# A 31-tap depthwise convolution: four channel chunks moved to plain fp32 pieces of 32x32 on TensorE, and the scaling of the memory rows moved from VectorE to ScalarE

**Trace summary.** How to read it: one execution, slowest core, us unless ns; L and a number is a source line. 1 busy time by engine, 2 the same in 40 slices (tenths; PEclk the granted TensorE clock), 3 DMA queues, 4 the chain that set the end, 5 groups by cost and what they waited for, 6 DMA issues and landing times.

```text
span 2613.6 us, 31291 instructions
## 1 busy us (share of the span) xinstructions
PE 2587.4 (99%) x12277; PEld 2134.0 (82%) x12277; DVE 988.7 (38%) x1343; ACT 916.8 (35%) x1260; POOL 1203.9 (46%) x618
## 2 busy tenths in 40 slices
PE   8999999999999999999999999999999999999999
PEld 7887888888888778888888888888888876888887
DVE  7987444122243444441122563311113244421213
ACT  4446343222233464432222413322223246422223
POOL 4656444444444554444444444444444456444442
PEclk9999999999999999999999999999999999999999
DMA  5453512333232214222332333232323332333331
GB/s 167 130 177 97 177 61 93 97 100 97 94 98 90 99 56 153 67 88 97 107 97 87 102 97 97 89 105 89 105 90 104 97 102 65 95 97 98 97 98 60
DMA packets 171582, 262.42 MB, mean 100 GB/s; under 512 B 16434, under 2 KB 80362, under 8 KB 170426
## 3 DMA queue, kind: packets, MB, share of 16 engines
q1 hardware_dynamic: 161162, 236.34, 28.2%
q10 hardware_dynamic: 10288, 24.26, 2.6%
HBM read 254.17 MB, written 11.61 MB: 102 GB/s over the span
## 4 chain that ended last, share of the span: by engine, by line
PE 95%; DVE 2%; ACT 1%; issue 1%; POOL 1%; DMA 0%; ACTq 0%; SPq 0%; DVEq 0%
PE ps L940 83%; PE ps L1044 3%; PE ps L966 2%; PE ps L1063 1%; PE ps L1200 1%; PE ps L1159 1%; PE ps L1135 1%; PE ps L1185 1%; PE ps L1106 0%; ACT prob L1680 0%; POOL w_lo L747 0%; ACT w_hi L1290 0%; DVE h_lo L1776 0%; PE ps L1089 0%; ACT pt L1691 0%
## 5 line engine op out<-in xcount | busy, mean ns | idle before, releaser
L747 POOL TENSOR_TENSOR w_lo<-stage,w_hi 128x1024 fp32r<-128x1024 f32 x444 | 1074.9, 2429 | 1265.1 <-ACT w_hi L1290 1265.0
L1290 ACT ACTIVATE w_hi<-stage 128x1024 fp32r<-128x1024 f32 x444 | 462.9, 1055 | 1098.9 <-PE ps L940 1069.3
L940 PE MATMUL ps<-h_hi,w_hi 128*128 128x512 f32 x1848 | 720.8, 390 | 0.0
L940 PE MATMUL ps<-h_hi,w_lo 128*128 128x512 f32 x1848 | 719.3, 389 | 0.0
L940 PE MATMUL ps<-h_lo,w_hi 128*128 128x512 f32 x1848 | 719.2, 389 | 0.0
L940 PEld LDWEIGHTS ps<-h_hi,w_hi 128*128 128x128 f32 x1848 | 347.2, 188 | 72.4 <-issue 0.5
L940 PEld LDWEIGHTS ps<-h_lo,w_hi 128*128 128x128 f32 x1848 | 347.2, 188 | 72.4 <-issue 0.5
L940 PEld LDWEIGHTS ps<-h_hi,w_lo 128*128 128x128 f32 x1848 | 347.0, 188 | 72.2
L940 PE MATMUL ps<-mid_hi,w_hi 128*128 128x512 f32 x976 | 379.7, 389 | 0.0
L940 PE MATMUL ps<-mid_lo,w_hi 128*128 128x512 f32 x976 | 379.7, 389 | 0.0
L940 PE MATMUL ps<-mid_hi,w_lo 128*128 128x512 f32 x976 | 379.7, 389 | 0.0
(11 more groups left out here) (267 smaller groups left out, 2597.2 us busy)
## 6 DMA issues: line engine op xcount, KB each, us to landing
stage<-in_ff_w SPq DMA_DIRECT2D x256, 256.0 KB, 2.9
stage<-in_ffn_w_gate SPq DMA_DIRECT2D x88, 256.0 KB, 2.8
stage<-in_ffn_w_up SPq DMA_DIRECT2D x88, 256.0 KB, 3.0
stage<-in_ffn_w_down SPq DMA_DIRECT2D x88, 256.0 KB, 2.9
stage<-in_conv_pw_w SPq DMA_DIRECT2D x48, 256.0 KB, 3.1
stage<-in_conv_w_in SPq DMA_DIRECT2D x48, 256.0 KB, 2.9
stage<-in_attn_w_qkv SPq DMA_DIRECT2D x48, 256.0 KB, 3.0
stage<-in_mem_wk SPq DMA_DIRECT2D x32, 256.0 KB, 3.1
```

Of the source, the lines that this page charges most:

```text
L747: pool.tensor_tensor(w_lo[:, slot], stage[:, slot], w_hi[:, slot].bitcast(F32), ALU.subtract).then_inc(tile_lo, 1)
L940: last = pe.matmul(ps[:, banks[n], 0:width], lhs, mov, start=k == 0 and m == 0, stop=k == 2 * tiles - 1 and m == 2)
L1290: act.activation(w_hi[:, slot], stage[:, slot], ACT.Copy).then_inc(tile_hi, 1)
```

**Old kernel.**

| | us |
|---|---|
| median of 3 runs (2615.52 to 2616.87) | 2615.81 |
| profiled execution, own time | 2615.46 |
| its span | 2613.6 |
| TensorE matmuls busy (share of the span) | 2587.4 (99%) |
| weight loads | 2134.0 (82%) |
| VectorE | 988.7 (38%) |
| ScalarE | 916.8 (35%) |
| GpSimd | 1203.9 (46%) |
| TensorE's share of the chain that ended last | 95% |

**Task.**

```python
u = h @ w_pw1 + b_pw1
a, gate = jnp.split(u, 2, axis=-1)
u = a * jax.nn.sigmoid(gate)
u = lax.conv_general_dilated(u, w_dw[:, None, :], window_strides=(1,), padding=[(CONV_WIDTH - 1, 0)],
        dimension_numbers=("NWC", "WIO", "NWC"), feature_group_count=D_MODEL) + b_dw      # CONV_WIDTH = 31
u = jax.nn.silu(layernorm(u, ln_g, ln_b))
return u @ w_pw2 + b_pw2
```

**Change tried.** VectorE now does all 31 taps of two pairs of chunks only, and the last nine taps (22 to 30) of the other two pairs. The other 22 taps of those four chunks are done on TensorE in plain fp32: for each tap sixteen matmuls, each with a 32x32 diagonal in one of sixteen pieces of the array. Piece (q, g) takes the 32 channels q of chunk 4 + g and writes partitions 32g to 32g + 31 of bank q. So the results come out with channel groups permuted, and the norm's gain and bias rows and the rows of `pw2` are loaded in that order. VectorE's part of these chunks is added by one more round of sixteen pieces with an identity. GpSimd makes the diagonals in two instructions, ScalarE copies the result out of PSUM, and the three-pass split of the input and the rounds of diagonals on ScalarE and GpSimd are gone. Apart from this, the two multiplies that scale the memory rows move from VectorE to ScalarE.

```diff
-DVE_PAIRS = 3
-CONV_PE = dict(psum_read=2)
+DVE_PAIRS = 2
+CONV_PE = dict(act_side=2, step=1)
-ROUNDS = [(0, 5), (5, 5), (10, 5), (15, 5), (20, 4), (24, 4)]
-PE_TAPS = 28
+PE_TAPS, DIAGONALS = 22, 2
+SUB = 32
...
-    pair_taps = [(p, k) for p in range(DVE_PAIRS) for k in range(TAPS)]
+    pair_taps = [(p, k) for p in range(4) for k in range(0 if p < DVE_PAIRS else PE_TAPS, TAPS)]
...
-    do("diag_hi_first", {})
     values(1, 0, UNIT_B, free=((part_lo, 0),))
-    do("diag_lo_first", {})
+    do("diagonals", {})
...
-    taps(DVE_PAIRS * TAPS)
-    do("late_taps", LATE_TAPS)
+    taps(4 * TAPS)
     do("conv_pe", CONV_PE)
...
(GpSimd)
+        def diagonals_of_taps():
+            pool.wait_ge(act_side, b.at("act_side"))
+            pool.tensor_tensor(half_ident[:, :], ident[:, 0:2 * SUB], ident[:, 2 * SUB:], ALU.add).then_inc(diagonals, 1)
+            pool.wait_ge(diagonals, 1)
+            pool.tensor_tensor(sub_ident[:, :], half_ident[:, 0:SUB], half_ident[:, SUB:], ALU.add).then_inc(diagonals, 1)
+            pool.wait_ge(diagonals, 2)
+            taps = vec[:, VECTORS["conv_dw_w"]:VECTORS["conv_dw_w"] + TAPS * DC].rearrange("p (k c) -> p k c", c=DC)
+            for first, end in ((0, PE_TAPS // 2), (PE_TAPS // 2, PE_TAPS)):
+                n = [P, end - first, 4, SUB]
+                pool.tensor_tensor(diag[:, first:end], sub_ident[:, :].unsqueeze(1).unsqueeze(1).broadcast_to(n),
+                                   taps[:, first:end, 2 * DVE_PAIRS:].unsqueeze(3).broadcast_to(n),
+                                   ALU.mult).then_inc(diagonals, 1)
...
(TensorE)
-        def turn_memory(layer, half, mem_scaled):
-            pe.wait_ge(step, mem_scaled)
+        def turn_memory(layer, half):
+            pe.wait_ge(rows_scaled, MB)
...
         def conv_pe():
-            pe.wait_ge(part_lo, b.at("part_lo", -2 * KV["part_lo"]))
-            for r in range(2 * len(ROUNDS)):
...
+            pe.wait_ge(t_ready, b.at("t_ready"))
+            pe.wait_ge(part_lo, b.at("part_lo", -KV["part_lo"]))
+            pe.wait_ge(diagonals, 2 + DIAGONALS)
+            def tap(weights, moving, first=False, end=False):
+                for g in range(4):
+                    to = slice(g * SUB, (g + 1) * SUB)
+                    for q in range(4):
+                        rows = slice(q * SUB, (q + 1) * SUB)
+                        last = pe.matmul(ps[to, UNIT_B + q, :], weights(g)[rows], moving(2 * DVE_PAIRS + g)[rows],
+                                         start=first, stop=end)
+                return last
+            for k in range(PE_TAPS):
+                tap(lambda g: diag[:, k, g, :], lambda c: u_pad[:, c, k:k + S], first=k == 0)
+            pe.wait_ge(step, b.at("step"))
+            tap(lambda g: sub_ident[:, :], lambda c: conv[:, c, :], end=True).then_inc(conv_done, 1)
+            pe.matmul(ps[:, MEAN, :], ones[:, :], acc[:, :], start=True, stop=False)
...
(ScalarE)
+            if first_group:
+                act.wait_ge(step, b.at("step", 1))
+                for i in range(MB):
+                    act.activation(memn[:, i, :], memn[:, i, :], ACT.Copy, scale=small[:, 2 + i:3 + i]).then_inc(rows_scaled, 1)
...
+        def conv_pe():
+            act.wait_ge(conv_done, 1)
+            act.activation(conv[:, 4:6, :], ps[:, UNIT_B:UNIT_B + 2, :], ACT.Copy).then_inc(act_side, 1)
+            act.wait_ge(step, b.at("step", 1))
+            act.activation(conv[:, 6:8, :], ps[:, UNIT_C:UNIT_C + 2, :], ACT.Copy).then_inc(act_side, 1)
...
(VectorE)
         def mem_rows(before):
             dve.reciprocal(small[:, 2:4], small[:, 2:4]).then_inc(step, 1)
-            dve.wait_ge(step, b.at("step", 1))
-            for i in range(MB):
-                dve.tensor_scalar(memn[:, i, :], memn[:, i, :], small[:, 2 + i:3 + i], None, ALU.mult).then_inc(step, 1)
...
-        def late_taps():
...
         def conv_pe():
-            dve.wait_ge(diag_used, 2 * len(ROUNDS))
-            dve.wait_ge(step, b.at("step"))
-            for a in range(2):
-                dve.tensor_tensor(conv[:, 2 * DVE_PAIRS + a, :], ps[:, UNIT_B + a, :], t[:, 2 + a, :],
-                                  ALU.add).then_inc(psum_read, 1)
+            dve.wait_ge(act_side, b.at("act_side", 1))
+            dve.tensor_tensor(t[:, 2:4, :], ps[:, UNIT_C:UNIT_C + 2, :], conv[:, 4:6, :], ALU.add).then_inc(step, 1)
```

More of the change, by code:

```diff
@@ L44 @@
 KV = dict(tiles=4, part_hi=2, part_lo=2)
-ROUNDS = [(0, 5), (5, 5), (10, 5), (15, 5), (20, 4), (24, 4)]
-PE_TAPS = 28
-LATE_TAPS = dict(step=2 * (TAPS - PE_TAPS) + 1)
+PE_TAPS, DIAGONALS = 22, 2
+SUB = 32
 HEADS, HEAD_DIM = 16, 64
@@ L76 @@
     "glu": dict(psum_read=2, gated=1, t_ready=1),
-    "glu_split": dict(psum_read=2, gated=1, t_ready=1, part_hi=1, part_lo=1),
     "cu": dict(psum_read=2, step=4),
@@ L88 @@
 STATS_SPLIT = dict(pe_side=1, act_side=2, step=1, rstd_ready=1)
-MEM_ROWS = dict(act_side=3, step=3)
+MEM_ROWS = dict(act_side=3, step=1, rows_scaled=2)
 MEM_TURN = dict(pe_side=2, part_hi=2, part_lo=2)
-PARTIAL_SUMS = (1, 2, 2)
+PARTIAL_SUMS = (1, 2, 0, 0)
+CENTRED = (2, 3, 0, 1)
 LN_CENTRED = dict(pe_side=1, step=7, squared=4)
@@ L352, in schedule @@
     normed("glu", "pw1", "h", first_group=True, summed=summed, units=(ACC, UNIT_A))
-    mem_scaled = b.count["step"]
     taps(2)
@@ L361, in schedule @@
     glu(1, UNIT_B, UNIT_C, free=((step, rows_read),), split_done=2, turn_layer=1,
-        turn_free=((t_ready, 0), (part_lo, -2)), mem_scaled=mem_scaled)
+        turn_free=((t_ready, 0), (part_lo, -2)))
     do("tables_out", {})
@@ L383, in schedule @@
     taps(2)
-    glu(3, UNIT_A, UNIT_B, "glu_split", free=((t_ready, 0), (part_lo, -6)), split_done=2, turn_layer=0,
-        turn_free=((part_lo, -4), (part_lo, -2)), mem_scaled=mem_scaled)
+    glu(3, UNIT_A, UNIT_B, free=((t_ready, 0), (part_lo, -6)), split_done=2, turn_layer=0,
+        turn_free=((part_lo, -4), (part_lo, -2)))
     taps(3)
-    keys(0, 0, UNIT_C, free=((part_lo, -1),), out_first=True)
+    keys(0, 0, UNIT_C, free=((part_lo, 0),), out_first=True)
     taps(7)
     keys(0, 1, UNIT_A, free=((psum_read, -1),))
-    taps(DVE_PAIRS * TAPS)
-    do("late_taps", LATE_TAPS)
+    taps(4 * TAPS)
     do("conv_pe", CONV_PE)
@@ L502, in build_in @@
     sq = at("sq", [P, DC, S], F32, R_MID)
[L503 to L507, removed]
+    u_pad = at("u_pad", [P, DC, PAD + S], F32, R_MID)
+    diag = at("diag", [P, PE_TAPS, 4, SUB], F32, R_MID + 17408)
+    half_ident, sub_ident = at("half_ident", [P, 2 * SUB], F32, R_MID + 28 * KB), at("sub_ident", [P, SUB], F32, R_MID + 28 * KB + 256)
     conv = at("conv", [P, DC, S], F32, R_A0)
@@ L558, in build_in @@
     rstd_ready = sem("rstd_ready")
-    scaled = sem("scaled")
+    scaled, rows_scaled = sem("scaled"), sem("rows_scaled")
     consts = sem("consts")
-    tap_parts, diag_hi, diag_lo = sem("tap_parts"), sem("diag_hi"), sem("diag_lo")
-    diag_used = sem("diag_used")
+    diagonals, conv_done = sem("diagonals"), sem("conv_done")
     keys_out, keys_back = sem("keys_out"), sem("keys_back")
@@ L580, in column, with squares_at @@
         return vec[:, j:j + 1]
-    def squares_at(p):
-        return ps[:, (UNIT_B, UNIT_C, UNIT_B)[p - 1]:(UNIT_B, UNIT_C, UNIT_B)[p - 1] + 2, :] if p else sq[:, 0:2, :]
+    def squares_at(m):
+        return ps[:, (UNIT_B, UNIT_C, UNIT_B)[m - 1]:(UNIT_B, UNIT_C, UNIT_B)[m - 1] + 2, :] if m else sq[:, 0:2, :]
     def half_rows(eo):
@@ L637, in build_in @@
         done = 0
+        if name in ("conv_ln_g", "conv_ln_b"):
+            r = first + 4
+            row_loads.append((vrow[r % P:r % P + 4, r // P, :], (flat_ap[4:8].rearrange("g (q p) -> q g p", q=4), 4)))
+            n = 4
         while done < n:
@@ L667, in pair, with by_sub, src @@
             return src
-        src_of = {"pw1": pair(A["conv_pw1_w"][0], A["conv_pw1_w"][0], D, 0), "pw2": plain(A["conv_pw2_w"][0]),
+        def by_sub(w):
+            def src(g, j, row0):
+                if j < DVE_PAIRS:
+                    return plain(w)(g, j, row0)
+                blocks = w[2 * DVE_PAIRS * P:, g * COLS:(g + 1) * COLS].rearrange("(g q p) n -> q g p n", g=4, q=4)
+                return [(stage_at[:, a, :], blocks[2 * (j - DVE_PAIRS) + a]) for a in (0, 1)]
+            return src
+        src_of = {"pw1": pair(A["conv_pw1_w"][0], A["conv_pw1_w"][0], D, 0), "pw2": by_sub(A["conv_pw2_w"][0]),
                   "fox_k": plain(A["kvf_w"][:, 0:D]), "fox_v": plain(A["kvf_w"][:, D:2 * D]),
@@ L799, in kv @@
             group("kv", src, g, "hm", dst, False, KV["tiles"])
-        schedule(b, dict(group=group, kv=kv, diag_lo_first=diag_lo_first, conv_pe=conv_pe, attend=attend))
+        schedule(b, dict(group=group, kv=kv, diagonals=diagonals_of_taps, attend=attend))
     @block.tensor
@@ L823, in group @@
                   layer=0, after=None, first_group=False, summed=None, units=None, free=None,
-                  turn_free=None, turn_layer=0, mem_scaled=0, closing=False, **_):
```

(94 more changed lines are left out.)

**After the run.** The kernel now needs 0.6% less time.

| | before | after |
|---|---|---|
| median (us) | 2616.34 (4 runs, 2615.52 to 2617.09) | 2600.01 (4 runs, 2598.93 to 2601.38) |
| span of the profiled execution | 2613.6 | 2597.1 |

The ratio is 0.994, with a 95% interval of 0.9928 to 0.9952: 16 us faster, about 1 us from the forecast.

A forecast was written before the change was run, and what follows sets the result against it. TensorE, busy 99% of the span, was taken to set the end, so only its work and early waits count. The terms -4.3 - 15.0 + 1.3 + 1.0 gave -17 us, so 2599 us, range 2592 to 2611.

The forecast's parts named there:

- memory rows: wait and slow matmuls behind it: Memory transposes: scaling on ScalarE leaves 0.3 us of TensorE's 4.07 us idle and no slow matmuls; 4.3 us back.
- convolution rounds: Convolution on TensorE: 23 rounds take 24.2 us instead of 39.2 us with the mean's matmul between; 15.0 us back.
- tail: copy and add before the mean: End of the convolution: a ScalarE copy, then an add, before the mean; 1.3 us more waiting.
- diagonals on GpSimd, with the slow matmuls: GpSimd before late weight tiles: 2.48 us of multiplies about doubles; 1 us lost, since ScalarE is relieved there.
- Sixteen pieces run side by side, a round 1.05 us: Convolution rounds: 0.86 us if wholly side by side; with more weight loads, an estimated 1.05 us.
- two column halves of the attention: Basis for overlap: sixteen plain fp32 records, 4.3 us one after another, took 2.37 us, 1.8 of 2.
- The strongest way to slower: Convolution: a row group's four column pieces take turns; round 3.4 us, convolution 79 us, about 2653 us; chance of slower 0.08.
- VectorE loses work and ends before TensorE's rounds: Convolution taps on VectorE: it loses about 30 us of work and should finish before TensorE's rounds end.
- The ends of the forecast's range: Whole kernel: 2592 us with rounds at 0.86 us and no GpSimd loss; 2611 us with rounds near 1.5 us.

**Why the prediction was right.**

The change made the kernel 16 us faster (2616.3 to 2600.0 us, ratio 0.994, interval 0.9928 to 0.9952); 2599 us had been forecast. The main cause is the convolution on TensorE. Its 168 matmuls (56 products with 128x128 diagonals, three passes each) took 39.2 us; the 23 rounds of sixteen 32x32 plain fp32 matmuls take 23.7 us, for 88 pairs of tap and chunk instead of 56. That is 0.70 us for a tap of a chunk before and 0.27 us after. It is the packing that gains: a single full plain fp32 matmul takes 0.86 us. The convolution was not put back alone; its part is read from the two traces, on the engine that sets the end, and fits the run with only the scaling of the memory rows put back, which was still 10.1 us faster than the kernel before it (without the memory rows and the first transposes the table below comes to 10.8).

Set against each other, the two traces give, up to the start of the `pw2` product:

| where | forecast (us) | measured (us) |
|---|---|---|
| memory rows: wait and slow matmuls behind it | -4.3 | -5.4 |
| convolution rounds | -15.0 | -15.4 |
| tail: copy and add before the mean | +1.3 | +0.7 |
| diagonals on GpSimd, with the slow matmuls | +1.0 | +4.5 |
| a smaller wait before the convolution | none | -0.6 |
| first transposes of the input | none | -0.9 |
| sum | -17.0 | -17.1 |

From there to the end the kernel lost some 0.6 us again (the spans differ by 16.5 us). The tail is 1.6 us longer on the chain, but the mean's 0.86 us is now hidden in it; 0.86 is taken off there, and the rounds are compared without it (39.2 to 23.7).

- *Sixteen pieces run side by side, a round 1.05 us.* Right: 23.72 / 23 = 1.03 us. One after another sixteen matmuls at the 0.86 us of a full one would take 13.8 us, so they overlap 13.3-fold. The forecast had taken it from two column halves of the attention, which overlapped 1.8 of 2. That row shows overlap for two pieces and none for sixteen, so the closeness of 1.05 is in part luck. With eight of the sixteen pieces left out of 21 rounds, a round took 0.87 us: eight pieces cost about as much as one plain fp32 matmul, and the other eight add 0.16 us. The page "TensorE: Matmul & The Clock Gate" of the Trainium skill, section "Part 3: Packing small matmuls — row/col tiling", gives a measured 10.6-fold for sixteen pieces of 32x32. The trace here has 13.3-fold, over a run of rounds and in plain fp32.
- *The strongest way to slower: the four column pieces of a row group take turns, 3.4 us a round, 2653 us.* It did not happen; a round took 1.03 us. The same section of that page of the Trainium skill says that a weight load overlaps running matmuls only where the row group differs; by itself that would make for such turns. The trace differs: four column pieces of each row group keep it in use, and their loads fit into 1.03 us with the rest.
- *The scaling on ScalarE gives back 4.3 us.* Right in kind: TensorE's wait before the memory transposes fell from 4.07 to 0.34 us. Besides this the eight transposes (1.97 to 1.06 us) and the matmuls behind them (48 of them: 11.64 to 10.92 us) no longer ran in part at half speed; in the kernel before, the granted clock was 0.50 just after the wait, 1.2 of 2.4 GHz. The forecast had counted one slow matmul, so this term was 1.1 us too small. With the scaling put back alone, the kernel took 2605.35 us, 5.3 us more.
- *GpSimd's diagonals cost 1 us, since ScalarE is relieved there.* This step failed: the forecast saw the multiplies double from 2.5 us and booked only 1 us of it. ScalarE's relief gave GpSimd nothing: ScalarE had made the high part that GpSimd waits for ahead of its own diagonals, so that GpSimd came to the last tile before its diagonals 3.74 us after the end of the gated product, before as after. The diagonals grew from 2.9 to 5.8 us, and TensorE had been 0.6 us short of a weight tile at this place already, so all of the growth became its wait (3.5 us), and the matmuls after it ran at a granted clock of 0.50 for some 3 us. The values of a memory attention, whose matmuls use these tiles, held TensorE for 27.1 us instead of 22.6. With the diagonals one step earlier, where GpSimd is idle between tiles, the kernel took 2595.01 us, 5.0 us less.
- *VectorE loses work and ends before TensorE's rounds.* Right: its last taps ended at 194.45 us, TensorE's identity round began at 202.2. That relief was needed: with 16 instead of 22 taps on TensorE, VectorE ended at 208.6 us, TensorE waited 12.8 us for it, and the kernel took 2605.35 us, though TensorE had six rounds less. In the kernel before, VectorE ended its last taps at 220.6 us, 2.3 us ahead of TensorE's end of the convolution; faster matmuls alone would have met that limit at once. That last point is read from the trace and the 16-tap run, and was not tried by itself.

That the sum came within about 1 us is luck. The errors have opposite signs: about 3.5 us more loss on GpSimd against 1.1 at the memory rows, 0.4 in the rounds, 0.6 in the tail, and 1.5 at two places not in the sum. The last of these, the first eight transposes of the input, took 1.1 us in this profile and in one of the experiments', and 2.0 us in the kernel before and in the other three; they don't go with the change. The ends of the forecast's range don't come out of what was named for them either: with the other terms as they stood, rounds at 0.86 us and no loss on GpSimd give about 2593.4 us and not 2592, rounds of 1.5 us about 2609 us and not 2611. The result lies well inside both.

**What to carry to other kernels.**

A block-diagonal product wastes a full array: with 32x32 pieces in all sixteen places a round costs little more than one matmul, so that plain fp32 in pieces beats three passes over full diagonals, although one plain fp32 matmul takes longer than the three passes (0.86 us against 0.70). Before work is made bigger on an engine that feeds weight tiles, look at whether the consumer already runs short of them at that place; if it does, put the work where that engine idles (5.0 us here). Where two engines share a task, take load off both: the one left behind sets the end.

**What the runs showed of the hardware.**

- A gap on TensorE can cost more than itself. After the 3.52 us wait of the changed kernel the clock was granted at half, and matmuls that start 0.23 us apart at full clock started 0.43 us apart; the 48 matmuls behind it took 12.75 us instead of 10.93. The same came after the 4.07 us wait of the kernel before. With 16 taps on TensorE, the clock stayed at 1.00 behind a wait of 2.24 us, and was at 0.50 behind the one of 12.81 us, where the identity round took 2.17 us. Windows of the changed kernel, first just before the wait, then just behind it, then later (window, length, TensorE busy, loads, VectorE, ScalarE, GpSimd, granted clock, DMA share, GB/s):

```profile
112.00:117.00 5.00, 5.00 (x23) 4.14 (x23) 5.00 (x9) 2.12 (x2) 4.84 (x5) 1.00 0.32 105
122.00:124.50 2.50, 2.50 (x8) 1.91 (x7) 2.50 (x5) 0.00 (x0) 2.50 (x2) 0.50 0.65 215
126.00:131.00 5.00, 5.00 (x23) 4.13 (x23) 2.84 (x5) 1.97 (x2) 5.00 (x3) 1.00 0.65 214
```

The same of the kernel before, behind its 4.07 us wait:

```profile
50.00:51.30 1.30, 1.30 (x5) 1.06 (x4) 1.30 (x3) 1.13 (x3) 0.00 (x0) 0.50 0.79 217
```

And with 16 taps on TensorE, behind the 12.81 us wait:

```profile
208.60:210.60 2.00, 1.95 (x32) 0.29 (x33) 0.00 (x0) 0.00 (x0) 0.00 (x0) 0.50 0.00 0
```

- The weight loads of 32x32 pieces, about 0.10 us each by their records, are far from adding up: a round has 32 of them and takes 1.03 us.
- Two additions of 128x512 on VectorE, from and to SBUF, took 3.94 us in the changed kernel while GpSimd made low parts, and 1.42 us in the kernel before at a place where GpSimd was idle. The same line of the kernel before took 4.29 us at another place, where GpSimd was making low parts (165.70 to 178.58 us). That GpSimd's work is the reason is read from the timelines, and was not tested. The changed kernel, GpSimd and VectorE:

```profile
161.27 20.02 POOL L753 TENSOR_TENSOR w_lo<-stage,w_hi 128x1024 fp32r<-128x1024 f32 x8 [4.65 <-ACT w_hi L1293]
...
163.11 3.94 DVE L2074 TENSOR_TENSOR acc<-acc,conv 128x512 f32<-128x512 f32 x2
```

The kernel before, VectorE:

```profile
167.28 4.29 DVE L2091 TENSOR_TENSOR acc<-acc,conv 128x512 f32<-128x512 f32 x2
...
214.92 1.42 DVE L2091 TENSOR_TENSOR acc<-acc,conv 128x512 f32<-128x512 f32 x2
```
